# A four-stage streaming encoder on one Trainium2 core: the last two units of a stage and the first two of the next worked token tile by token tile

## The chip, the cores and the metric

One core of one Trainium2 chip runs the whole program as a single launch. The metric is the device time of that launch in microseconds (us); smaller is better. The kernel before takes 1473.82 us (median of 3 runs, 1473.3 to 1475.4).

## The reference, cut to what matters

256 tokens of width 1024 pass through two layers of two blocks each. Every block adds its output to the residual stream `h` and begins with an RMSNorm of `h`, so a block's first matmul needs the block before it to be complete for the tokens it reads:

```python
h = h + even_mixer(rmsnorm(h, ev_norm_mix), ...)      # w_in: 1024x3584, w_out: 1024x1024
h = h + swiglu(rmsnorm(h, ev_norm_ffn), w1, w3, w2)   # 1024x2816 twice, 2816x1024
h = h + conformer_conv(rmsnorm(h, od_norm_mix), ...)  # pw1 1024x2048, conv of 31 taps, pw2 1024x1024
h = h + moe_swiglu(rmsnorm(h, od_norm_ffn), ...)      # router 1024x8, top 2 of 8 experts
return rmsnorm(h, final_norm)
```

All of it is float32.

## The kernel before, in words

The program is written by hand, engine by engine, with semaphores; nothing is scheduled by a planner, so the order of the code in each engine's block is the order of its queue. The 256 tokens are two **token tiles** of 128 rows (`TT` = 2), one token per partition.

Weights come in **units** of 1 MB (128 x 2048 float32). For each unit SP issues a DMA into one of six `raw` slots; ScalarE (ACT) rounds it into `w_hi` (line 321) and VectorE (DVE) writes the rest into `w_lo` (line 326), each with three slots; TensorE (PE) uses it and counts `unit_done`. A float32 product is three matmuls in the float32r type (`three`, lines 1218 to 1220): hi with hi, hi with lo, lo with hi. ACT and DVE make a unit's split two units ahead (`tick`, `AHEAD` = 2).

There are two ways to use a unit. `by_channel` holds weights (128 x 128) still and streams the 256 transposed tokens past them: 2 column blocks x 8 row blocks x 3 = 48 matmuls of 256 columns, into one PSUM bank. `to_stream` holds activations still and streams the weights: 2 x 2 tiles x 2 halves x 3 = 48 matmuls of 512 columns, into four banks, two for each token tile. The last unit of such a stage does token tile 0 first and counts `tile_done` after it.

A **stage border** is where a stage of `to_stream` units (the output projection, the SwiGLU's second half, the second pointwise layer) gives way to the next norm. There are three that the change touches: before the SwiGLU (border 1, at 147 us), before the conformer block (border 2, at 340 us) and before the expert block (border 3, at 467 us). At each: DVE adds PSUM to `h` (`residual`, line 826), ACT sums squares (`squares`, line 548), POOL makes the reciprocal root (lines 462 and 464), DVE writes the normalised `xs` (`norm_rows`, line 811), PE transposes `xs` with 16 matmuls against the identity (`turn_stream`, line 1268), ACT rounds the result into `xT_hi` (line 555) and DVE writes `xT_lo` (`turned_lo`, line 817). Meanwhile PE runs `spin`, matmuls on constants whose result nobody reads (line 1276). In `turn_stream` each PSUM bank collects two row blocks of both token tiles, so no copy can start before the second tile is transposed. At border 3 the transposed rows feed the router (line 1424) in plain float32, and DVE's queue leads from `norm_rows` over line 1047 (memset), 326 (a split), 1056 (`xs_lo`) to line 1059, which copies the router's logits.

Of the kernel before, what the change touches and what calls it, by code (L numbers as in the profile page):

```python
# [7 lines left out]
P = 128  # L8
F32 = mybir.dt.float32
# [4 lines left out]
ALU = mybir.AluOpType  # L14
# [86 lines left out]
def build_program(nc, x, ev_norm_mix, ev_w_in, ev_conv_w, hgrn_lower_bounds, ev_gnorm, ev_w_out,  # L101
# [3 lines left out]
    with ExitStack() as ctx:  # L105
# [234 lines left out]
        def load(sp, k, src, turn=0):  # L340

            if k >= RAW:
                sp.wait_ge(lo_done, RAW * turn + k - RAW + 1)
            sp.dma_start(raw[:, k % RAW, :].rearrange("p (r n) -> p r n", r=src.shape[1]),
                         src).then_inc(landed[k % RAW], 16)

        def cols(w, n0, n):

            return w[:, bass.ds(n0, n)].rearrange("(k p) n -> p k n", p=P)
# [189 lines left out]
        def _(act):  # L539
            def squares(n, p=None):  # L540

                for t in range(TT):
# [5 lines left out]
                    act.activation(xs[:, t, :], h[:, t, :], ACT.Square,  # L548
                                   accum_out=ss[:, t:t + 1]).then_inc(sq_done, 1)

            def turned_hi(n, b0):
# [57 lines left out]

            for j in range(N_OUT):  # L610
# [12 lines left out]
            turned_hi(1, 4)  # L623

# [13 lines left out]
            for m in range(PAIRS // 3 * 3, PAIRS):  # L638
                up_ticks(m)
            for j in range(N_DOWN):  # L640
                tick(U_DOWN + j)

            squares(2)
            turned_hi(2, 0)

# [47 lines left out]
            for j in range(4):  # L693
# [9 lines left out]
                act.activation(act_hi[:, 512 * j:512 * (j + 1)], zz[j % 2], ACT.Copy).then_inc(z_hi, 1)  # L703
            for j in range(N_PW2):
                tick(U_PW2 + j)

            squares(3)
            for j in range(4):
                act.wait_ge(turned, 12 + j + 1)
                act.activation(xTf[:, 2 * j:2 * j + 2, :], ps[:, j, :].rearrange("p (c t) -> p c t", c=2),  # L710
                               ACT.Copy).then_inc(xh_done, 1)
            for t in range(TT):
# [79 lines left out]
        def _(dve):  # L792
# [10 lines left out]

            def norm_rows(n):

                dve.wait_ge(row_in, 16 * (n + 1 + (n >= 3)))
                for t in range(TT):
# [11 lines left out]

            def residual(n, banks, last):  # L820

                for t in range(TT):
# [108 lines left out]
            for j in range(N_OUT - 1):  # L931
# [15 lines left out]
                if j == 1:  # L947
                    for b in range(2):
# [27 lines left out]
            for j in range(N_DOWN - 1):  # L976
                tick(U_DOWN + j)
            residual(1, 4, U_PW1 - 1)

            norm_rows(2)  # L980
            dve.memset(glu[:, :, 0:PAD], 0.0)
            turned_lo(2, 0)
            tick(U_PW1 - 1)

# [57 lines left out]
            dve.wait_ge(bias_added, 2)  # L1042
            residual(2, 4, DENSE - 1)

            norm_rows(3)

# [167 lines left out]
        def _(pe):  # L1214
# [31 lines left out]
            def to_stream(k, j, n, banks):  # L1246
# [13 lines left out]
                ins.then_inc(unit_done, 1)  # L1260

            def turn_stream(n, b0):

# [95 lines left out]
            turn_stream(1, 4)  # L1359
            spin(2, 0)  # L1360

            def up_pair(m, i=0, first=False):
                if not first:
                    pe.wait_ge(up_mul, 3 * i + m - 2)
                by_channel(U_UP + 2 * m, 2 * (m % 3), i, 1 if first and m == 0 else None)
                by_channel(U_UP + 2 * m + 1, 2 * (m % 3) + 1, i)

            for m in range(3):
                up_pair(m, 0, True)
# [5 lines left out]
            pe.wait_ge(up_mul, PAIRS - 2)  # L1375
            for j in range(N_DOWN):
# [4 lines left out]
            turn_stream(2, 0)  # L1381
            for j in range(N_PW1 // 2):
                if j >= 2:
                    pe.wait_ge(glu_done, 2 * (j - 1))
                by_channel(U_PW1 + 2 * j, 4 + 2 * (j % 2), 0, 2 if j == 0 else None)
                by_channel(U_PW1 + 2 * j + 1, 5 + 2 * (j % 2))
# [26 lines left out]
            for j in range(N_PW2):  # L1413
                pe.wait_ge(z_lo, j + 1)
                to_stream(U_PW2 + j, j, N_PW2, 4)

            spin(9, 0)
# [169 lines left out]
```

## Time and profile before

| | |
|---|---|
| runs (3) | 1473.3, 1473.82, 1475.4 us |
| profiled execution, its own time | 1474.48 us |
| its span | 1472.7 us |
| PE busy | 1435.4 us (97%) |
| DVE busy | 1184.8 us (80%) |
| ACT busy | 961.4 us (65%) |
| mean granted TensorE clock | 0.992 of full speed |

The span runs from the first instruction to the last of the profiled execution; its own time holds 1.78 us more. PE is TensorE's matmuls, PEld its weight loads, which are listed as an engine of their own and overlap the matmuls. A matmul's row begins when it may start and its end is modelled, so neighbouring matmuls overlap: what one costs in a stream is the distance from start to start, not its duration.

### The profile page before, as it was taken

The numbers are of one execution on the slowest core, as the hardware profiler recorded it, in microseconds if no ns is written. First come the engines' busy times: TensorE is split into PE (matmuls) and PEld (weight loads), VectorE is DVE, ScalarE is ACT, GpSimd is POOL, SyncE is SP. The second block draws the span as 40 slices with busy tenths as digits, with TensorE's granted clock in tenths as the row PEclk, the third lists the DMA queues.
The fourth block names the chain that finished last, engine by engine and source line by source line (L and its number), as shares of the span: only waits on it lengthen the run. The fifth ranks groups of instructions, "written<-read, shape, count | busy, mean of one in ns | idle before, by whom it ended". The sixth has DMA issues, their size and how long they took to land.

```text
span 1472.7 us, 18631 instructions
## 1 busy us (share of the span) xinstructions
PE 1435.4 (97%) x7580; PEld 1231.6 (84%) x7581; DVE 1184.8 (80%) x946; ACT 961.4 (65%) x799; POOL 102.0 (7%) x125
## 2 busy tenths in 40 slices
PE   7999999999899899999999999999999999999997
PEld 6998999989777788888888888888888888888885
DVE  4776655546975898899899899889989989988996
ACT  5544443435785677777777777777777767777774
POOL 0320000002960000000000000000000000000000
PEclk9999999999999999999999999999999999999999
DMA  9644565554403599999999999999999999999993
GB/s 289 217 138 158 158 190 182 197 184 148 156 17 128 200 359 361 383 362 374 336 352 357 381 376 351 362 350 362 359 383 364 353 360 362 349 366 386 360 361 140
DMA packets 203017, 425.91 MB, mean 289 GB/s; under 512 B 7682, under 2 KB 52866, under 8 KB 202930
## 3 DMA queue, kind: packets, MB, share of 16 engines
q1 hardware_dynamic: 202066, 421.56, 80.5%
q0 software_dynamic: 864, 3.15, 0.6%
q8 instruction: 60, 0.98, 0.3%
q14 instruction: 27, 0.22, 0.0%
HBM read 423.63 MB, written 1.05 MB: 288 GB/s over the span
## 4 chain that ended last, share of the span: by engine, by line
PE 90%; ACT 3%; DVE 2%; POOL 2%; issue 1%; DMA 1%; SPq 0%; POOLq 0%; DVEq 0%; ACTq 0%
PE ps L1218 28%; PE ps L1220 28%; PE ps L1219 28%; PE ps L1523 2%; POOL work L520 2%; ACT diag L681 1%; DMA raw<-in_ev_w_in 1%; PE ps L1292 1%; PE ps L1276 1%; PE ps L1452 1%; ACT xs L660 1%; PE ps L1453 1%; PE ps L1466 0%; PE ps L1467 0%; DVE w_lo L326 0%
## 5 line engine op out<-in xcount | busy, mean ns | idle before, releaser
L326 DVE TENSOR_TENSOR w_lo<-raw,w_hi 128x2048 fp32r<-128x2048 f32 x399 | 914.4, 2294 | 180.5 <-ACT w_hi L321 178.6
L321 ACT ACTIVATE w_hi<-raw 128x2048 fp32r<-128x2048 f32 x399 | 763.9, 1916 | 250.2 <-PE ps L1220 237.8
L1218 PE MATMUL ps<-w_hi,xT_hi 128*128 128x512 f32 (+1 forms) x960 | 373.6, 389 | 1.4 <-DVE xT_lo L1102 1.4
L1220 PE MATMUL ps<-w_hi,xT_lo 128*128 128x512 f32 (+1 forms) x960 | 367.8, 383 | 0.0
L1219 PE MATMUL ps<-w_lo,xT_hi 128*128 128x512 f32 (+1 forms) x960 | 367.1, 382 | 0.0
L1218 PE MATMUL ps<-w_hi,act_hi 128*128 128x512 f32 x600 | 235.4, 392 | 3.0 <-DVE act_lo L1038 1.8
L1219 PE MATMUL ps<-w_lo,act_hi 128*128 128x512 f32 x600 | 234.2, 390 | 0.0
L1220 PE MATMUL ps<-w_hi,act_lo 128*128 128x512 f32 x600 | 234.2, 390 | 0.0
L1218 PEld LDWEIGHTS ps<-w_hi,xT_hi 128*128 128x128 f32 x960 | 180.5, 188 | 36.9 <-DVE w_lo L326 2.3
L1220 PEld LDWEIGHTS ps<-w_hi,xT_lo 128*128 128x128 f32 x960 | 180.4, 188 | 36.1
L1219 PEld LDWEIGHTS ps<-w_lo,xT_hi 128*128 128x128 f32 x960 | 180.7, 188 | 33.4
L1218 PE MATMUL ps<-xT_hi,w_hi 128*128 128x256 f32 x640 | 183.6, 287 | 5.1 <-DVE w_lo L326 2.4
L1219 PE MATMUL ps<-xT_lo,w_hi 128*128 128x256 f32 x640 | 182.4, 285 | 0.0
L1220 PE MATMUL ps<-xT_hi,w_lo 128*128 128x256 f32 x640 | 182.4, 285 | 0.0
L1218 PEld LDWEIGHTS ps<-w_hi,act_hi 128*128 128x128 f32 x600 | 113.1, 188 | 26.4 <-DVE act_lo L1038 2.1
L1220 PEld LDWEIGHTS ps<-w_hi,act_lo 128*128 128x128 f32 x600 | 113.0, 188 | 23.8
L1219 PEld LDWEIGHTS ps<-w_lo,act_hi 128*128 128x128 f32 x600 | 113.1, 189 | 22.7
L1218 PEld LDWEIGHTS ps<-xT_hi,w_hi 128*128 128x128 f32 x640 | 124.3, 194 | 6.3 <-DVE w_lo L326 2.3
L1219 PEld LDWEIGHTS ps<-xT_lo,w_hi 128*128 128x128 f32 x640 | 124.2, 194 | 0.0
L1220 PEld LDWEIGHTS ps<-xT_hi,w_lo 128*128 128x128 f32 x640 | 124.2, 194 | 0.0
L462 POOL TENSOR_SCALAR ms<-ss 128x1 f32<-128x1 f32 x10 | 2.3, 231 | 1228.4 <-ACT xs L548 1228.4
L520 POOL TENSOR_TENSOR work<-work,xs 128x256 f32<-128x256 f32 x67 | 60.2, 913 | 26.2 <-ACT xs L660 23.6
(209 smaller groups left out, 909.2 us busy)
## 6 DMA issues: line engine op xcount, KB each, us to landing
raw<-in_od_moe_w SPq DMA_DIRECT2D x336, 1024.0 KB, 7.1
raw<-in_ev_ffn_w SPq DMA_DIRECT2D x33, 1024.0 KB, 5.3
raw<-in_ev_w_in SPq DMA_DIRECT2D x14, 1024.0 KB, 9.7
raw<-in_od_w_pw SPq DMA_DIRECT2D x12, 1024.0 KB, 5.2
raw<-in_ev_w_out SPq DMA_DIRECT2D x4, 1024.0 KB, 4.8
h<-in_x SPq DMA_DIRECT2D x2, 512.0 KB, 3.9
out<-xs SPq DMA_DIRECT2D x4, 256.0 KB, 2.2
row<-in_ev_norm_mix POOLq DMA_DIRECT2D x1, 512.0 KB, 6.7
```

The lines of the kernel that those rows point to most:

```text
L321: act.activation(hi_unit(k), raw[:, k % RAW, :], ACT.Copy).then_inc(hi_done, 1)
L326: dve.tensor_tensor(lo_unit(k), raw[:, k % RAW, :], hi_unit(k).bitcast(F32), ALU.subtract).then_inc(lo_done, 1)
L520: pool.tensor_tensor(dwc[:, c, :], dwc[:, c, :], prod[:, step % PRODUCTS, :], ALU.add).then_inc(pool_step, 1)
L660: ins = act.activation(prod[:, step % PRODUCTS, :], glu[:, c, tap:tap + T], ACT.Copy, scale=wt)
L681: act.activation(diag[:, n % DIAGS, :], ident, ACT.Copy, scale=vecT[:, c, V_DW + tap:V_DW + tap + 1]).then_inc(diag_ready, 1)
L1218: pe.matmul(into, a_hi, b_hi, start=start, stop=False)
L1219: pe.matmul(into, a_hi, b_lo, start=False, stop=False)
L1220: return pe.matmul(into, a_lo, b_hi, start=False, stop=stop)
L1276: pe.matmul(ps[:, bank, 0:256], ident, cst[:, 0:256], start=True, stop=True)
L1292: ins = pe.matmul(ps[:, 4 + t, P * hd:P * (hd + 1)], a[:, at], b[:, at], start=True, stop=True)
L1452: pe.matmul(to, xs_hi[:, t, ch], which, start=t == 0, stop=False)
L1523: ins = pe.transpose(ps[:, 4, P * b:P * (b + 1)], moe_p[(c - 1) % 2][:, P * b:P * (b + 1)], ident)
```

## The change

On PE, `last_two` takes the place of `to_stream` for the last two units of the three stages: all of token tile 0 for both units, then `tile_done`, then all of tile 1. `unit_done` for the unit before the last now comes 12 matmuls before the end. At borders 1 and 2, `first_pair` replaces the spins, `turn_stream` and the first two `by_channel` units: each token tile is transposed by itself, into PSUM banks of its own, and the two units run as four pieces of one token tile (`by_tokens_of`), in the order unit 1 tile 0, unit 2 tile 0, unit 1 tile 1, unit 2 tile 1. A piece is again 48 matmuls, now of 128 columns each. At border 3 the transposes and the router go tile by tile and the 9 spins are gone. ACT and DVE follow tile by tile; on ACT the split of the next stage's second unit moves between the two tiles' squares.

```diff
-            for b in range(2):
-                pe.wait_ge(yb_lo, b + 1)
-                to_stream(U_OUT + 2 + b, 2 + b, N_OUT, 0)
-            spin(9, 7)
-            turn_stream(1, 4)
-            spin(2, 0)
+            last_two(U_OUT + 2, N_OUT, 0, yb_lo, -1)
+            first_pair(U_UP, 1, 4, 0)
...
+            def by_tokens_of(k, bank, n, t):
+                pe.wait_ge(lo_done, k + 1)
+                for m in range(2):
+                    for c in range(KD):
+                        if m == 0 and c % 4 == 0:
+                            pe.wait_ge(xl_done, 4 * n + 2 * t + c // 4 + 1)
+                        at = slice(256 * c + P * m, 256 * c + P * (m + 1))
+                        xt = slice(T * c + P * t, T * c + P * (t + 1))
+                        ins = three(ps[:, bank, T * m + P * t:T * m + P * (t + 1)], hi_unit(k)[:, at], lo_unit(k)[:, at],
+                                    xT_hi[:, xt], xT_lo[:, xt], c == 0, c == KD - 1)
+                if t == 1:
+                    ins.then_inc(unit_done, 1)
+
+            def first_pair(k, n, b0, bank):
+                turn_tokens(n, b0, 0)
+                by_tokens_of(k, bank, n, 0)
+                turn_tokens(n, b0, 1)
+                by_tokens_of(k + 1, bank + 1, n, 0)
+                by_tokens_of(k, bank, n, 1)
+                by_tokens_of(k + 1, bank + 1, n, 1)
...
-            spin(9, 0)
-            turn_stream(3, 0)
-            pe.wait_ge(res_added, 12)
+            last_two(DENSE - 2, N_PW2, 4, z_lo, 1)
             pe.wait_ge(router_in, 16)
-            for c in range(KD):
-                if c % 2 == 0:
-                    pe.wait_ge(xh_done, 12 + c // 2 + 1)
-                ins = pe.matmul(ps[0:E, 4, 0:T], router[:, c, :], xTf[:, c, :], start=c == 0, stop=c == KD - 1)
+            for t in range(TT):
+                turn_tokens(3, 0, t)
+                for c in range(KD):
+                    if c % 4 == 0:
+                        pe.wait_ge(xh_done, 12 + 2 * t + c // 4 + 1)
+                    ins = pe.matmul(ps[0:E, 4, P * t:P * (t + 1)], router[:, c, :], xTf[:, c, P * t:P * (t + 1)],
+                                    start=c == 0, stop=c == KD - 1)
```

On DVE and ACT (border 1; border 2 is alike, and border 3 has `squares` and the copies tile by tile too):

```diff
-            residual(0, 0, U_UP - 1)
-            norm_rows(1)
-            turned_lo(1, 4)
+            residual(0, 0, U_UP - 1, [0])
+            norm_rows(1, [0])
+            residual(0, 0, U_UP - 1, [1])
+            tile_lo(1, 4, 0)
             tick(U_UP - 1)
+            norm_rows(1, [1])
+            tile_lo(1, 4, 1)
...
-            squares(1)
-            turned_hi(1, 4)
+            squares(1, None, [0])
+            tick(U_UP - 1)
+            tile_hi(1, 4, 0)
+            squares(1, None, [1])
+            tile_hi(1, 4, 1)
```

PE's queue at border 1 before, from the last matmul of the output projection to the first of the SwiGLU (`cst` holds the identity and constants; the operand named first after the arrow is the moving one; sizes are those of the output):

```order
L1220 MATMUL ps<-w_hi,act_lo 128x512
L1276 MATMUL ps<-cst 128x256 x9
L1268 MATMUL ps<-cst,xs 128x128 x16
L1276 MATMUL ps<-cst 128x256 x2
L1218 MATMUL ps<-xT_hi,w_hi 128x256
L1219 MATMUL ps<-xT_lo,w_hi 128x256
```

The same place in the changed kernel:

```order
L1250 MATMUL ps<-w_hi,act_lo 128x512
L1315 MATMUL ps<-cst,xs 128x128 x8
L1248 MATMUL ps<-xT_hi,w_hi 128x128
L1249 MATMUL ps<-xT_lo,w_hi 128x128
L1250 MATMUL ps<-xT_hi,w_lo 128x128
...
L1315 MATMUL ps<-cst,xs 128x128 x8
```

The 11 spins are gone; eight transposes, then 48 matmuls of 128 columns, then the other eight transposes, and 144 more matmuls of 128 columns follow where 96 of 256 columns stood.

DVE's queue at border 1 before, with the semaphores that a row waits for (line 826 is the residual, 811 the norm):

```order
L826 TENSOR_TENSOR h<-h,ps 128x512 [waits tile_done]
L826 TENSOR_TENSOR h<-h,ps 128x512
L826 TENSOR_TENSOR h<-h,ps 128x512 [waits unit_done]
L826 TENSOR_TENSOR h<-h,ps 128x512
L811 SCALAR_TENSOR_TENSOR xs<-h,rstd,row 128x512 [waits rstd_ready,row_in]
```

And in the changed kernel (851 is the residual, 830 the norm, 842 writes `xT_lo`, 326 is the split of the second unit):

```order
L851 TENSOR_TENSOR h<-h,ps 128x512 [waits tile_done]
L851 TENSOR_TENSOR h<-h,ps 128x512
L830 SCALAR_TENSOR_TENSOR xs<-h,rstd,row 128x512 [waits rstd_ready,row_in]
L830 SCALAR_TENSOR_TENSOR xs<-h,rstd,row 128x512
L851 TENSOR_TENSOR h<-h,ps 128x512 [waits unit_done]
L851 TENSOR_TENSOR h<-h,ps 128x512
L842 TENSOR_TENSOR xT_lo<-ps,xT_hi 128x4x128 [waits xh_done] x2
L326 TENSOR_TENSOR w_lo<-raw,w_hi 128x2048 [waits hi_done]
L830 SCALAR_TENSOR_TENSOR xs<-h,rstd,row 128x512 [waits rstd_ready,row_in]
```

The norm of tile 0 now stands ahead of the residual of tile 1, and tile 0's `xT_lo` and a weight split stand ahead of the norm of tile 1.

## Rows read from the trace of the kernel before

**Rows 1.** The page: engine busy times, the chain by engine, ACT's weight split.
```profile
PE 1435.4 (97%) x7580; PEld 1231.6 (84%) x7581; DVE 1184.8 (80%) x946; ACT 961.4 (65%) x799; POOL 102.0 (7%) x125
...
PE 90%; ACT 3%; DVE 2%; POOL 2%; issue 1%; DMA 1%; SPq 0%; POOLq 0%; DVEq 0%; ACTq 0%
...
L321 ACT ACTIVATE w_hi<-raw 128x2048 fp32r<-128x2048 f32 x399 | 763.9, 1916 | 250.2 <-PE ps L1220 237.8
```

**Rows 2.** Timeline of PE at border 1: start us, duration us, instructions (merged).
```profile
147.04 4.05 PE L1276 MATMUL ps<-cst 128*128 128x256 f32 x18
150.93 1.91 PE L1268 MATMUL ps<-cst,xs 128*128 128x128 f32 x16
...
153.69 0.36 PE L1218 MATMUL ps<-xT_hi,w_hi 128*128 128x256 f32 x1
```

**Rows 3.** Timeline of DVE, POOL and ACT at border 1.
```profile
144.52 1.28 DVE L826 TENSOR_TENSOR h<-h,ps 128x512 f32<-128x512 f32 x2 [4.66 <-PE ps L1220]
147.24 1.28 DVE L826 TENSOR_TENSOR h<-h,ps 128x512 f32<-128x512 f32 x2 [1.44 <-PE ps L1220]
...
147.43 0.57 POOL L464 TENSOR_TENSOR rstd<-ms,mhalf 128x1 f32<-128x1 f32 x1
...
148.56 1.06 ACT L548 ACTIVATE xs<-h 128x1024 f32<-128x1024 f32 x1 [1.57 <-DVE h L826]
...
150.65 1.42 DVE L811 SCALAR_TENSOR_TENSOR xs<-h,rstd,row 128x512 f32<-128x512 f32 x2 [0.80 <-POOL rstd L464]
152.85 2.48 DVE L817 TENSOR_TENSOR xT_lo<-ps,xT_hi 128x512 fp32r<-128x512 f32 x4 [0.78 <-ACT xT_hi L555]
155.25 4.48 DVE L326 TENSOR_TENSOR w_lo<-raw,w_hi 128x2048 fp32r<-128x2048 f32 x2
```

**Rows 4.** Timeline of PE at border 2: first spins, first matmul of the next stage.
```profile
340.34 4.04 PE L1276 MATMUL ps<-cst 128*128 128x256 f32 x18
...
346.99 0.36 PE L1218 MATMUL ps<-xT_hi,w_hi 128*128 128x256 f32 x1 [0.85 <-DVE xT_lo L817]
```

**Rows 5.** Timeline of PE: second and 96th matmul of border 1's first two units.
```profile
153.88 0.28 PE L1219 MATMUL ps<-xT_lo,w_hi 128*128 128x256 f32 x1
...
165.15 0.28 PE L1220 MATMUL ps<-xT_hi,w_lo 128*128 128x256 f32 x1
```

**Rows 6.** Timeline of PE's weight loads as 512-column float32r matmuls begin after a wait.
```profile
136.02 0.19 PEld L1218 LDWEIGHTS ps<-w_hi,act_hi 128*128 128x128 f32 x1 [1.43 <-DVE act_lo L950]
136.13 0.19 PEld L1219 LDWEIGHTS ps<-w_lo,act_hi 128*128 128x128 f32 x1
```

**Rows 7.** Timeline of weight loads of the 8-column matmuls of lines 1434 to 1439.
```profile
479.80 0.30 PEld L1434 LDWEIGHTS ps<-msk,cst 128*128 128x128 f32 x2 [1.35 <-DVE msk L1072]
480.02 0.30 PEld L1435 LDWEIGHTS ps<-msk,cst 128*128 128x128 f32 x2
...
482.37 0.55 PEld L1439 LDWEIGHTS ps<-msk,cst 128*128 128x128 f32 x2
```

**Rows 8.** Busy time by stretch; PEclk is the granted TensorE clock.
```profile
core 0: us, PE busy (x) PEld busy (x) DVE busy (x) ACT busy (x) POOL busy (x), PEclk, DMA share, GB/s
...
482.40:486.00 3.60, 3.60 (x19) 3.60 (x19) 1.93 (x10) 0.60 (x1) 0.00 (x0) 0.53 0.00 0
```

**Rows 9.** Timeline: 8 plain float32 matmuls of 128 columns, two records each.
```profile
94.92 1.95 PE L1292 MATMUL ps<-xs 128*128 128x128 f32 x16
```

**Rows 10.** Timeline of ACT, DVE and PE behind border 3.
```profile
468.51 1.06 ACT L548 ACTIVATE xs<-h 128x1024 f32<-128x1024 f32 x1 [1.50 <-DVE h L826]
...
470.61 1.42 DVE L811 SCALAR_TENSOR_TENSOR xs<-h,rstd,row 128x512 f32<-128x512 f32 x2 [0.81 <-POOL rstd L464]
...
475.55 2.35 DVE L1056 TENSOR_TENSOR act_lo<-xs,act_hi 128x1024 fp32r<-128x1024 f32 x2
477.82 0.17 DVE L1059 COPY lg<-ps 128x16 f32<-128x16 f32 x1
...
477.08 0.29 PE L1429 MATMUL ps<-cst,lgT 8*128 8x8 f32 x2
```

More of the change, by code:

```diff
@@ L345, in load, with tile_cols @@
                          src).then_inc(landed[k % RAW], 16)
+        def tile_cols(xT, part, t):
+            return xT[:, 4 * T * part:4 * T * (part + 1)].rearrange("p (c t s) -> p c t s", c=4, t=TT)[:, :, t, :]
         def cols(w, n0, n):
@@ L539, in _, with squares @@
         def _(act):
-            def squares(n, p=None):
-                for t in range(TT):
+            def squares(n, p=None, tiles=range(TT)):
+                for t in tiles:
                     ready, value = (x_in[t], 16) if n == 0 else (res_added, 4 * (n - 1) + 2 * (t + 1))
@@ L549, in squares, with tile_hi @@
                                    accum_out=ss[:, t:t + 1]).then_inc(sq_done, 1)
+            def tile_hi(n, b0, t):
+                for part in range(2):
+                    act.wait_ge(turned, 4 * n + 2 * t + part + 1)
+                    act.activation(tile_cols(xT_hi, part, t), ps[:, b0 + 2 * t + part, :].rearrange("p (c s) -> p c s", c=4),
+                                   ACT.Copy).then_inc(xh_done, 1)
             def turned_hi(n, b0):
@@ L608, in _ @@
                                    ACT.Copy).then_inc(cross_copied, 1)
-            for j in range(N_OUT):
+            for j in range(N_OUT - 1):
                 tick(U_OUT + j)
@@ L639, in _ @@
                 up_ticks(m)
-            for j in range(N_DOWN):
+            for j in range(N_DOWN - 1):
                 tick(U_DOWN + j)
-            squares(2)
-            turned_hi(2, 0)
+            squares(2, None, [0])
+            tick(U_PW1 - 1)
+            tile_hi(2, 0, 0)
+            squares(2, None, [1])
+            tile_hi(2, 0, 1)
             made = [0]
@@ L703, in _ @@
                 act.activation(act_hi[:, 512 * j:512 * (j + 1)], zz[j % 2], ACT.Copy).then_inc(z_hi, 1)
-            for j in range(N_PW2):
+            for j in range(N_PW2 - 1):
                 tick(U_PW2 + j)
[L707 to L711, printed above, removed]
+            for t in range(TT):
+                squares(3, None, [t])
+                if t == 0:
+                    tick(DENSE - 1)
+                for part in range(2):
+                    act.wait_ge(turned, 12 + 2 * t + part + 1)
+                    act.activation(xTf[:, 4 * part:4 * (part + 1), P * t:P * (t + 1)],
+                                   ps[:, 2 * t + part, :].rearrange("p (c s) -> p c s", c=4), ACT.Copy).then_inc(xh_done, 1)
             for t in range(TT):
@@ L802, in tick, with norm_rows @@
                 split_lo(dve, k + AHEAD)
-            def norm_rows(n):
+            def norm_rows(n, tiles=range(TT)):
                 dve.wait_ge(row_in, 16 * (n + 1 + (n >= 3)))
-                for t in range(TT):
+                for t in tiles:
                     dve.wait_ge(rstd_ready, 2 * n + t + 1)
@@ L818, in turned_lo, with tile_lo, residual @@
                                       xT_hi[:, 512 * j:512 * (j + 1)].bitcast(F32), ALU.subtract).then_inc(xl_done, 1)
-            def residual(n, banks, last):
-                for t in range(TT):
+            def tile_lo(n, b0, t):
+                for part in range(2):
+                    dve.wait_ge(xh_done, 4 * n + 2 * t + part + 1)
+                    dve.tensor_tensor(tile_cols(xT_lo, part, t), ps[:, b0 + 2 * t + part, :].rearrange("p (c s) -> p c s", c=4),
+                                      tile_cols(xT_hi, part, t).bitcast(F32), ALU.subtract).then_inc(xl_done, 1)
+            def residual(n, banks, last, tiles=range(TT)):
+                for t in tiles:
                     dve.wait_ge(*((tile_done, n + 1) if t == 0 else (unit_done, last + 1)))
@@ L977, in _ @@
                 tick(U_DOWN + j)
-            residual(1, 4, U_PW1 - 1)
-            norm_rows(2)
+            residual(1, 4, U_PW1 - 1, [0])
+            norm_rows(2, [0])
+            residual(1, 4, U_PW1 - 1, [1])
+            tile_lo(2, 0, 0)
+            tick(U_PW1 - 1)
+            norm_rows(2, [1])
+            tile_lo(2, 0, 1)
             dve.memset(glu[:, :, 0:PAD], 0.0)
-            turned_lo(2, 0)
-            tick(U_PW1 - 1)
             def conv_taps(start, n=None):
@@ L1042, in _ @@
             dve.wait_ge(bias_added, 2)
-            residual(2, 4, DENSE - 1)
-            norm_rows(3)
+            residual(2, 4, DENSE - 1, [0])
+            norm_rows(3, [0])
+            residual(2, 4, DENSE - 1, [1])
+            norm_rows(3, [1])
             dve.memset(ps[:, 6:8, :], 0.0).then_inc(moe_ready, 1)
@@ L1260, in to_stream, with last_two @@
                 ins.then_inc(unit_done, 1)
+            def last_two(k0, n, banks, ready, offset):
+                for t in range(TT):
+                    for k, j in ((k0, n - 2), (k0 + 1, n - 1)):
+                        if t == 0:
+                            pe.wait_ge(ready, j + offset)
+                            pe.wait_ge(lo_done, k + 1)
+                        for r in range(2):
+                            at = slice(T * (2 * j + r) + P * t, T * (2 * j + r) + P * (t + 1))
+                            for half in range(2):
+                                wt = slice(D * r + 512 * half, D * r + 512 * (half + 1))
+                                ins = three(ps[:, banks + 2 * t + half, :], act_hi[:, at], act_lo[:, at],
+                                            hi_unit(k)[:, wt], lo_unit(k)[:, wt], False, j == n - 1 and r == 1)
+                        if t == 1:
+                            ins.then_inc(unit_done, 1)
+                        elif j == n - 1:
+                            ins.then_inc(tile_done, 1)
@@ L1364, in up_pair @@
                     pe.wait_ge(up_mul, 3 * i + m - 2)
-                by_channel(U_UP + 2 * m, 2 * (m % 3), i, 1 if first and m == 0 else None)
+                by_channel(U_UP + 2 * m, 2 * (m % 3), i)
                 by_channel(U_UP + 2 * m + 1, 2 * (m % 3) + 1, i)
-            for m in range(3):
+            for m in range(1, 3):
                 up_pair(m, 0, True)
@@ L1375, in _ @@
             pe.wait_ge(up_mul, PAIRS - 2)
-            for j in range(N_DOWN):
+            for j in range(N_DOWN - 2):
                 pe.wait_ge(up_lo, j + 1)
                 to_stream(U_DOWN + j, j, N_DOWN, 4)
-            spin(9, 0)
-            turn_stream(2, 0)
-            for j in range(N_PW1 // 2):
+            last_two(U_PW1 - 2, N_DOWN, 4, up_lo, 1)
+            first_pair(U_PW1, 2, 0, 4)
+            for j in range(1, N_PW1 // 2):
                 if j >= 2:
                     pe.wait_ge(glu_done, 2 * (j - 1))
-                by_channel(U_PW1 + 2 * j, 4 + 2 * (j % 2), 0, 2 if j == 0 else None)
+                by_channel(U_PW1 + 2 * j, 4 + 2 * (j % 2))
                 by_channel(U_PW1 + 2 * j + 1, 5 + 2 * (j % 2))
```

15 lines of the change are left out of this document (13 added, 2 removed).

## The prediction

> **What bounds the kernel now.** I read the page first: PE is busy for 97% of the span and makes 90% of the chain that ended last [rows 1], so a saving on another engine counts only where PE waits for it, and an extra microsecond of PE counts in full almost everywhere. Then I read the timelines at the borders, PE's first. At border 1 the projection's last matmul is followed at 147.04 us by spins, then transposes, then spins, and the next stage's first real matmul is at 153.69 [rows 2]: 6.65 us in which PE does only 16 useful transposes. At border 2 it is 340.34 to 346.99, again 6.65 us [rows 4]. The spins hide the wait, so PE's busy share does not show it. The timelines of the other engines show what it consists of: residual of tile 1, squares, reciprocal root, norm, transposes, `xT_hi`, `xT_lo`, one after the other [rows 3]. This is what the change attacks. What it pays with shows only in the starts of single matmuls: the work moved into the gap is cut into matmuls of 128 columns, and there are twice as many.
>
> **The gap.** E is the end of the stage's matmuls, 147.04 in the trace. Tile 0 of both last units is now complete after 24 of 48 matmuls instead of 36. Twelve such matmuls are 147.24 - 144.52 = 2.72 us (the two residuals' starts [rows 3]), so the residual of tile 0 starts at 144.52 - 2.72 = 141.8. From that residual to the end of the reciprocal root it took 148.00 - 144.52 = 3.48 us, and a tile's norm takes 1.42 [rows 3]: tile 0 is normalised at 146.7, before E. So its transposes can run at E itself. ACT's inserted split costs nothing here: it needs the unit before the last, done at E - 2.7, takes 1.92 us [rows 1] and ends before the transposes do; without that cover it would push `xT_hi` back by what sticks out. The binding chain after E is DVE's: residual of tile 1 at E + 0.20 (147.24), 1.28 us, then `xT_lo` of tile 0, which stands behind it in the queue, 2.48 / 4 = 0.62 for the first half, and 0.22 until PE starts (152.85 + 0.62 against 153.69) [rows 2, 3]. **First real matmul at E + 2.3** instead of E + 6.65: 4.3 us gained at each of borders 1 and 2.
>
> **The pair.** Before, the two units are 96 matmuls of 256 columns. From the second at 153.88 to the 96th at 165.15 are 94 steps, 0.120 us each [rows 5]; 96 x 0.120 = 11.5 us, so from E to the end of the pair it was 18.2 us. Now they are 192 matmuls of 128 columns. No row shows a float32r matmul of 128 columns, so its price p is bounded:
>
> - From below: matmuls here cost 0.120 us at 256 columns and 2.72 / 12 = 0.227 at 512 [rows 3, 5], so 256 columns of streaming are 0.107; 128 columns by streaming alone would be 0.120 - 0.053 = 0.066.
> - From above: a plain float32 matmul of 128 columns runs as two records; 8 of them take 1.95 us [rows 9], about 0.112 a record and 0.224 a matmul.
> - What decides between them is the weight load, which every one of these matmuls has. After a wait, the first load and the second are 136.13 - 136.02 = 0.11 us apart [rows 6]: the first matmul cannot start until its own weights are in, and only then is there room for the next. And matmuls of a mere 8 columns, with two loads of 128 x 128 each, step by 480.02 - 479.80 = 0.22 us, 0.11 a load [rows 7]. So a 128 x 128 load of four-byte weights takes 0.11 us however little is streamed; 256 columns just cover it, 128 do not.
>
> I take **p = 0.112**, the load's rate, which also the 128-column records show [rows 9]; 0.107 to 0.120 remains open around it (the streaming time of 256 columns, and the whole step at 256 columns with its overhead).
>
> Here a rule of the Trainium skill speaks against my price. "TensorE: Matmul & The Clock Gate", section "Back-to-back issue gap", gives about 81 ns for a matmul of 128 columns in a sustained stream of load and matmul pairs. By that, the 192 matmuls would take an estimated 15.6 us. The same page, section "LDWEIGHTS (loading the stationary operand)", has a load take its column count over 1.2 GHz, 107 ns for 128; the 0.11 us of the loads here agrees with that second rule, and I let the measured loads decide.
>
> **The sum for a border.** E + 2.3; 48 matmuls, 5.4 us; the other 8 transposes, 0.9 us (16 in 1.91 us [rows 2], 0.11 each); 144 matmuls, 16.1 us: E + 24.7 against E + 18.2, **6.5 us slower**. The waits inside are covered: tile 1's norm on DVE follows the second half of `xT_lo` and a split (4.48 / 2 = 2.24 us [rows 3]) and is done by E + 6.4, while PE reaches its transposes at E + 7.6; the split of the second unit ends by E + 5.0 and is needed at E + 8.5. If that cover were gone (p small), PE would wait for tile 1's norm. The next units need splits that wait for `unit_done` of the pair: the third unit's split needs only the stage before, the fourth's the pair's first unit, which is done 5.4 us before the pair's end, and a unit's splits take 1.92 + 2.24 us. Before, the distance was much the same. Behind border 2 the convolution starts from the first pair's result on all engines, so it moves by the whole 6.5 us. POOL's next row load is issued after tile 1's norm, a microsecond later, and is needed only at the next border; SP's weight loads run ahead of the splits and gain slack. Neither costs anything.
>
> **Border 3.** The first units there are not touched; only the router's way is shortened. But before the change, the transposed logits were ready soon after 477.08, and DVE took them up at 477.82, directly from `xs_lo` [rows 10]: DVE's queue decides, not the router. DVE after E does the same work as before, except tile 0's norm, which used to lie in its wait for tile 1's root. So the 3.9 us of spins are removed at no gain. On ACT the copies of tile 0 now stand ahead of the squares of tile 1: tile 0's second copy ends about E + 1.7, while the squares started at 468.51, E + 1.5 [rows 10]. **+0.25 us.** Bounds: after small matmuls and waits the granted clock is 0.53 for the 3.6 us from 482.40 [rows 8], which costs the gathers there up to half of them, 1.8 us. With fewer spins this may miss the gathers or come twice: -1.8 to +2 us.
>
> **Sum.** 6.5 + 6.5 + 0.25 = 13.2 us. The profiled execution took 1474.48 us, 0.66 above the median; added to it 1487.7, added to the median of 1473.82 **1487.0 us**, +0.9%.
>
> **The rivals.**
>
> - *Not slower: loads hide.* The weight load of one matmul runs beside the stream of the one before, and if it hid further, p would be 0.066. For it: in a stream the loads do lie beside the matmuls. Against it: the 8-column rows show that loads in a row cannot follow each other faster than 0.11 [rows 7]. The point from which it decides is 2.3 + 0.9 + 192 p = 18.2, p = 0.078. At 0.066 DVE's queue holds the second tile (its second norm half is written at E + 6.4), the pair ends at E + 16.4, 1.8 us are gained per border: 1473.82 - 3.6 + 0.25 = 1470.5. Chance 0.05. With p between this and 0.09 the time stays within 3 us of the old one, and I give that 0.05. The skill's 81 ns from the section cited above lies there: by that page an estimated 1475.
> - *Much slower: double price.* If 128-column float32r matmuls run as plain float32 does, or if the half-filled stream lets the clock fall, p is about 0.22. For the second: at the granted clock of 0.53 (the lower level, 1.2 GHz), two loads take 0.55 us from first to last instead of 0.30 [rows 7, 8], 0.22 a load or more. Against the first: all float32r matmuls here show one record; against the second: loads and streams go on without idle time, and the low clock followed idle stretches. Then 2.3 + 0.9 + 42.2 = 45.4 us, 27 us more per border: 1528. Chance 0.10.
> - *The change does not do what it says*, since tile 0 is not ready at E. For this its chain would have to be over 0.3 us later than worked out; each such microsecond costs one per border and stays inside the range.
>
> **How the numbers follow.** The forecast has a chance of 0.80. Its own range: p from 0.107 to 0.120 is -1.9 to +3.1 us over 384 matmuls, border 3 -1.8 to +2, the start of the chain half a microsecond each way at both borders, the runs' own spread of 1 to 2 us: 1482 to 1496 with the ends rounded outward. With 0.20 outside I keep that as the range. Below 0.2%, 3 us, a measurement of this kernel cannot be told from no change. Slower 0.91 (forecast, double price, and a little of the middle case), same 0.06, faster 0.03.
>
> **What would show it.** Right: at both borders the first matmul some 2.3 us after the last of the stage, then starts 0.11 us apart, and the pair's end near E + 24.7; DVE's logits copy no earlier after E than before. Wrong: starts 0.07 to 0.08 apart (the first rival), 0.22 apart or a granted clock near 0.5 in the pair (the second), or PE waiting between the pieces for tile 1.

## The result: slower by 2.2%, more than twice the loss forecast

The changed kernel took 1506.5 us (median of 4 runs, 1503.4 to 1509.0), the kernel before 1474.6 in the same comparison (1473.3 to 1476.0): a ratio of 1.0217, 95% interval 1.0194 to 1.0240, so +32 us where +13 was forecast, above the stated range of 1482 to 1496 us. The profiled execution is the 1509.0 one (span 1507.1). Its page, the rows that answer to [rows 1]; PE has 150 more records and 30 us more busy time:

```profile
PE 1465.2 (97%) x7730; PEld 1264.0 (84%) x7731; DVE 1185.1 (79%) x946; ACT 961.7 (64%) x799; POOL 107.4 (7%) x125
...
PE 90%; ACT 2%; DVE 2%; POOL 2%; issue 1%; DMA 1%; SPq 0%; POOLq 0%; DVEq 0%; ACTq 0%
...
L321 ACT ACTIVATE w_hi<-raw 128x2048 fp32r<-128x2048 f32 x399 | 763.9, 1916 | 243.1 <-PE ps L1250 231.1
```

Border 1, the timeline of PE (start, duration, instructions), answering to [rows 2, 5]. The stage's last matmul is followed at E = 144.29 by the transposes of tile 0:

```profile
144.29 1.03 PE L1315 MATMUL ps<-cst,xs 128*128 128x128 f32 x8
146.52 0.30 PE L1248 MATMUL ps<-xT_hi,w_hi 128*128 128x128 f32 x1 [1.20 <-DVE xT_lo L842]
146.66 0.28 PE L1249 MATMUL ps<-xT_lo,w_hi 128*128 128x128 f32 x1
146.77 0.27 PE L1250 MATMUL ps<-xT_hi,w_lo 128*128 128x128 f32 x1
146.88 0.28 PE L1248 MATMUL ps<-xT_hi,w_hi 128*128 128x128 f32 x1
...
149.28 0.41 PE L1250 MATMUL ps<-xT_hi,w_lo 128*128 128x128 f32 x1
149.49 0.41 PE L1248 MATMUL ps<-xT_hi,w_hi 128*128 128x128 f32 x1
...
186.95 0.52 PE L1248 MATMUL ps<-xT_hi,w_hi 128*128 128x256 f32 x1
```

The first narrow matmul is at E + 2.23, and the starts are 0.11 us apart. From 149 on, some 2.4 us after the narrow matmuls had begun, they are 0.21 apart, and the next pair begins only at 186.95: E + 42.7. The busy time by stretch at the two borders says why; the first column behind the engines is the granted clock (1.00 is 2.4 GHz, 0.50 is 1.2 GHz):

```profile
core 0: us, PE busy (x) PEld busy (x) DVE busy (x) ACT busy (x) POOL busy (x), PEclk, DMA share, GB/s
144.00:147.00 3.00, 1.80 (x15) 1.46 (x14) 2.55 (x6) 2.08 (x4) 0.00 (x0) 1.00 0.00 0
147.00:150.00 3.00, 3.00 (x25) 3.00 (x24) 2.22 (x2) 0.05 (x1) 2.63 (x2) 0.82 0.00 0
...
155.00:185.00 30.00, 30.00 (x143) 30.00 (x142) 5.97 (x4) 5.39 (x5) 0.00 (x0) 0.50 0.19 56
...
190.00:200.00 10.00, 10.00 (x86) 10.00 (x85) 4.58 (x2) 2.95 (x3) 0.00 (x0) 1.00 0.34 107
...
368.00:377.00 9.00, 9.00 (x45) 9.00 (x44) 2.51 (x5) 1.40 (x3) 1.44 (x3) 0.50 0.51 175
...
378.00:393.00 15.00, 15.00 (x136) 15.00 (x136) 4.58 (x2) 3.82 (x4) 0.00 (x0) 1.00 0.20 71
```

At border 1 the clock is at its lower level from 149 on, through the whole rest of the pair, and 3 us into the 256-column matmuls that follow at 186.95 (the stretch from 189 to 190 has 0.56, the next 1.00). At border 2 it is down for some 10 us and comes back inside the pair. In both, PE is busy all the time: the busy share shows nothing of it. Border 2 in the timeline, answering to [rows 4]: E = 363.36, the same idle 1.20 us, first matmul at E + 2.23, pair's end at 392.78, E + 29.4; the transposes of tile 1 stand between the first narrow quarter and the other three:

```profile
363.36 1.03 PE L1315 MATMUL ps<-cst,xs 128*128 128x128 f32 x8
365.59 0.30 PE L1248 MATMUL ps<-xT_hi,w_hi 128*128 128x128 f32 x1 [1.20 <-DVE xT_lo L842]
...
374.24 1.93 PE L1315 MATMUL ps<-cst,xs 128*128 128x128 f32 x8
...
392.78 0.33 PE L1248 MATMUL ps<-xT_hi,w_hi 128*128 128x256 f32 x1
```

Tile 1 on the way there, border 1, the timeline of POOL and DVE:

```profile
141.68 0.18 POOL L466 TENSOR_SCALAR ms<-ss 128x1 f32<-128x1 f32 x1 [12.11 <-ACT xs L552]
...
147.13 2.09 POOL L466 TENSOR_SCALAR ms<-ss 128x1 f32<-128x1 f32 x1 [4.61 <-ACT xs L552]
...
149.95 1.41 DVE L830 SCALAR_TENSOR_TENSOR xs<-h,rstd,row 128x512 f32<-128x512 f32 x2 [0.78 <-POOL rstd L468]
```

Tile 1's norm is done at E + 7.07, not at the E + 6.4 of the prediction: it waits for POOL, whose first instruction is listed with 2.09 us for tile 1 against 0.18 for tile 0. At full clock PE reaches tile 1's transposes at E + 7.6 (the first experiment below), so this cost nothing, but the cover was 0.5 us and not 1.2.

Border 3, the timeline of DVE, answering to [rows 10]: with E = 499.96 the logits copy follows at E + 10.99, directly from `xs_lo`; before it was 10.83.

```profile
508.68 2.35 DVE L1086 TENSOR_TENSOR act_lo<-xs,act_hi 128x1024 fp32r<-128x1024 f32 x2
510.95 0.17 DVE L1089 COPY lg<-ps 128x16 f32<-128x16 f32 x1
```

The kernel before needed 18.2 us from E to the pair's end at either border (the next pair begins at 165.27 and at 358.57). Against that, E to the pair's end took 24.4 us more at border 1 and 11.2 more at border 2, 35.6 us together; the profiled time is 34.5 us above that of before (1509.0 against 1474.5). How much of them is the narrow stream at full clock, and why the clock fell and stayed down, the trace alone doesn't tell: before the pair there is both something new (1.2 us of idle) and something gone (the spins), and the pair itself is new.

### The profile page after: what moved, and what is told of

Read it like the earlier page. It is cut to its first block, busy times and chain, and to the rows that moved or that the text cites. A ratio compares the mean times of both kernels' runs of the same rounds, so it can differ in the third digit from the quotient of the medians.

```text
span 1507.1 us, 18940 instructions
## 1 busy us (share of the span) xinstructions
PE 1465.2 (97%) x7730; PEld 1264.0 (84%) x7731; DVE 1185.1 (79%) x946; ACT 961.7 (64%) x799; POOL 107.4 (7%) x125
## 4 chain that ended last, share of the span: by engine, by line
PE 90%; ACT 2%; DVE 2%; POOL 2%; issue 1%; DMA 1%; SPq 0%; POOLq 0%; DVEq 0%; ACTq 0%
PE ps L1248 28%; PE ps L1250 28%; PE ps L1249 28%; PE ps L1598 2%; POOL work L524 2%; ACT diag L697 1%; DMA raw<-in_ev_w_in 1%; PE ps L1373 1%; PE ps L1527 1%; PE ps L1528 1%; ACT xs L676 1%; PE ps L1542 0%; PE ps L1541 0%; DVE w_lo L326 0%; PE ps L1467 0%
## 5 line engine op out<-in xcount | busy, mean ns | idle before, releaser
L1248 PE MATMUL ps<-xT_hi,w_hi 128*128 128x256 f32 (+1 forms) x704 | 210.0, 298 | 5.8 <-DVE xT_lo L842 2.4
L1249 PE MATMUL ps<-xT_lo,w_hi 128*128 128x256 f32 (+1 forms) x704 | 208.7, 296 | 0.0
L1250 PE MATMUL ps<-xT_hi,w_lo 128*128 128x256 f32 (+1 forms) x704 | 208.5, 296 | 0.0
L1248 PEld LDWEIGHTS ps<-xT_hi,w_hi 128*128 128x128 f32 x704 | 145.5, 207 | 7.2 <-issue 3.3
L1249 PEld LDWEIGHTS ps<-xT_lo,w_hi 128*128 128x128 f32 x704 | 145.8, 207 | 0.0
L1250 PEld LDWEIGHTS ps<-xT_hi,w_lo 128*128 128x128 f32 x704 | 145.6, 207 | 0.0
L466 POOL TENSOR_SCALAR ms<-ss 128x1 f32<-128x1 f32 x10 | 6.1, 610 | 1252.2 <-ACT xs L552 1252.2
```

The lines of the kernel that those rows point to most:

```text
L1248: pe.matmul(into, a_hi, b_hi, start=start, stop=False)
L1249: pe.matmul(into, a_hi, b_lo, start=False, stop=False)
L1250: return pe.matmul(into, a_lo, b_hi, start=False, stop=stop)
```

## The experiments

Two theories came first. **A**: the stream of 128-column matmuls itself lets the clock fall. **B**: the idle 1.2 us ahead of it does, which the spins used to fill. The first four kernels were built to tell them apart.

**Fill the gap** (the changed kernel; line in `first_pair`):

```diff
                 turn_tokens(n, b0, 0)
+                spin(3, b0 + 3)
                 by_tokens_of(k, bank, n, 0)
```

> The changed kernel with three spins (dummy float32 matmuls of 256 columns) put back between the transposes of tile 0 and the first narrow matmul at borders 1 and 2, so that TensorE no longer idles 1.2 us there. Nothing of the result changes. Theory A (the stream of 128-column matmuls itself lets the granted clock fall): the clock falls in the pair all the same, steps of 0.213 us, 1503 to 1511 us. Theory B (the idle 1.2 us ahead of the pair makes the clock fall): the pair keeps 0.111 us a step at both borders, 1486 to 1489 us.

Measured: 1485.97 us (1484.65 to 1487.04), ratio 1.0085 [1.0068, 1.0102]. The timeline of PE at border 1, with no idle time, and the busy time by stretch:

```profile
144.26 1.03 PE L1315 MATMUL ps<-cst,xs 128*128 128x128 f32 x8
145.13 1.46 PE L1358 MATMUL ps<-cst 128*128 128x256 f32 x6
146.50 0.30 PE L1248 MATMUL ps<-xT_hi,w_hi 128*128 128x128 f32 x1
...
168.81 0.33 PE L1248 MATMUL ps<-xT_hi,w_hi 128*128 128x256 f32 x1
```

By stretch:

```profile
147.00:168.00 21.00, 21.00 (x191) 21.00 (x190) 9.06 (x7) 5.30 (x6) 3.23 (x3) 1.00 0.39 126
...
347.00:368.00 21.00, 21.00 (x191) 21.00 (x190) 9.34 (x8) 6.08 (x5) 3.00 (x3) 1.00 0.37 126
```

Three spins of 0.45 us, done while PE waited anyway, give 20.5 us back. The clock stays at 1.00 through both pairs; the first ends at 168.81, E + 24.55, the second at E + 24.54. Theory A falls; the median stands at the lower end of B's range. Against this kernel the changed one spends 18.1 us more at border 1 (42.66 - 24.55) and 4.9 at border 2 (29.42 - 24.54).

**Spins among the narrow matmuls** (the changed kernel, in `by_tokens_of`):

```diff
+                        if c % 4 == 3:
+                            spin(1, (bank // 4) * 4 + 3)
```

> The changed kernel with one spin of 256 columns (0.43 us at full clock) after every fourth step of the three-matmul group, so after every 12 narrow matmuls: 16 spins, 6.9 us, in each narrow pair. Nothing of the result changes. Theory A, if the spins make up for the narrow stream: the granted clock stays at 1.00 through both pairs, steps of 0.111 us, and the time is 1474.6 + 13 + 2 x 6.9 = 1501 us; if so few are not enough, the clock still falls and the spins come on top, 1515 to 1535 us. Theory B: the idle stretch ahead is still there, the clock falls as in the changed kernel, 1515 to 1535 us.

Measured: 1525.6 us (1524.4 to 1527.9), ratio 1.0356 [1.0339, 1.0373]. The busy time by stretch:

```profile
148.00:182.00 34.00, 34.00 (x272) 33.13 (x273) 12.90 (x11) 8.20 (x9) 3.23 (x3) 1.00 0.35 109
...
359.00:408.00 49.00, 49.00 (x205) 46.45 (x203) 6.60 (x6) 6.19 (x5) 0.61 (x1) 0.50 0.22 74
```

The idle stretch ahead was 1.20 us at border 1 and 1.19 at border 2; behind the first the clock held, behind the second it was down from 357 to 411, to the pair's end at 408.6 and 2.8 us into the next pair's 256-column matmuls. Both theories allowed 1515 to 1535, so this run doesn't part them. It shows that the clock does not always fall behind this idle stretch (here with spins among the narrow matmuls, in the kernel with a block below without), and that at border 2 single spins scattered among the narrow matmuls did not bring it back.

**First pair wide** (the changed kernel, with the last units by tiles and border 3 as changed):

```diff
                 turn_tokens(n, b0, 0)
-                by_tokens_of(k, bank, n, 0)
+                spin(8, b0 + 3)
                 turn_tokens(n, b0, 1)
-                by_tokens_of(k + 1, bank + 1, n, 0)
-                by_tokens_of(k, bank, n, 1)
-                by_tokens_of(k + 1, bank + 1, n, 1)
+                spin(2, bank)
+                by_channel(k, bank, 0, n)
+                by_channel(k + 1, bank + 1)
```

Not shown: DVE's split of the second unit moves behind tile 1's `xT_lo`, and `by_channel` waits for the copies of tile 1.

> The changed kernel, but the first pair behind borders 1 and 2 is computed with matmuls of 256 columns as before, after both tiles' transposes, with spins (8 and 2) in the waits; the two last units by tiles and border 3 stay as changed. Nothing of the result changes. Theory A and theory B with the price of the narrow pair as the whole loss: the clock holds in the pair, first matmul of the pair about 6.6 us after the last of the stage as before, 1473 to 1477 us. If another part of the change carries a loss (last units by tiles, border 3): above 1478 us.

Measured: 1474.59 us (1472.45 to 1476.08), ratio 1.0004 [0.9995, 1.0014]. The other parts of the change cost nothing that can be measured; what it loses, it loses by the narrow pair and what stands before it.

**A narrow pair without a gap** (the kernel before, only the tenth pair of the up stage in 192 matmuls of 128 columns; `narrow`, not shown, does one unit, tile 0 first and then tile 1):

```diff
-            for m in range(PAIRS // 3 * 3, PAIRS):
-                up_pair(m)
+            m = PAIRS // 3 * 3
+            pe.wait_ge(up_mul, m - 2)
+            narrow(U_UP + 2 * m, 2 * (m % 3))
+            narrow(U_UP + 2 * m + 1, 2 * (m % 3) + 1)
+            up_pair(m + 1)
```

> The kernel before, with a single pair in the middle of the SwiGLU up stage (the tenth) computed in 192 matmuls of 128 columns; there are no transposes and no idle time around it. Nothing of the result changes. Theory A: the clock falls inside this pair or soon behind it, and the loss is more than 192 x 0.111 - 11.5 = 9.8 us: 1488 to 1505 us. Theory B: clock 1.00 throughout, loss 9.8 us, 1483 to 1486 us.

Measured: 1483.5 us (1482.7 to 1484.3), ratio 1.0064 [1.0047, 1.0081]: 9.5 us, the price of the narrow pair at full clock. The stretch by windows:

```profile
256.00:276.00 20.00, 20.00 (x182) 20.00 (x180) 5.96 (x4) 4.83 (x4) 0.00 (x0) 1.00 0.46 154
```

Theory B stood, but it said nothing on how long a fall lasts. Three more theories on that. **C**: 256-column matmuls bring the clock back in some 4 us, 128-column ones keep it down. **D**: it stays down for long whatever follows. **E**: a narrow pair recovers as fast as a wide one. The next two kernels have the same idle stretches in the middle of the up stage, ahead of wide and of narrow pairs (the wide one is shown):

```diff
             for m in range(PAIRS // 3 * 3, PAIRS):
-                up_pair(m)
+                pe.wait_ge(up_mul, m)
+                by_channel(U_UP + 2 * m, 2 * (m % 3))
+                by_channel(U_UP + 2 * m + 1, 2 * (m % 3) + 1)
```

**Idle, then wide:**

> The kernel before; TensorE waits ahead of the last two pairs of the SwiGLU up stage for the product of the pair just ended, so that it idles there twice, an estimated 2 to 3 us each; the pairs stay at 256 columns. Nothing of the result changes. Theory C (an idle stretch lets the clock fall, 256-column matmuls bring it back within about 4 us, and 128-column ones keep it down): 4 to 6 us of idle and at most 2.5 us for each fall, 1478 to 1485 us, no low stretch longer than 6 us there. Theory D (whatever follows, the clock stays down for tens of us behind such an idle stretch): 1490 us or more.

Measured: 1474.89 us (1473.75 to 1478.64), ratio 1.0010 [1.0000, 1.0019]. **Idle, then narrow** (`narrow` in place of `by_channel`):

> The same two idle stretches as in the kernel with idle time ahead of 256-column pairs, and both pairs in 128-column matmuls. Nothing of the result changes. At full clock 2 x 9.8 us for the narrow pairs and 4 to 6 us of idle: 1498 to 1501 us. Theory C: the clock falls behind at least one of the two and stays down for 10 us or more of that pair, 1506 to 1540 us. Theory E (the narrow pair recovers as fast as the wide one, and the border's long fall has another cause): low stretches of at most 6 us, 1498 to 1505 us.

Measured: 1514.45 us, ratio 1.0311 [1.0257, 1.0365]; three of its runs took 1513.6 to 1514.5, one 1532.6. The idle stretches came out shorter than expected, 0.87 and 0.78 us in both kernels. In the profiled execution of the wide one no fall followed either. In the narrow one, the timeline of PE and the busy time by stretch:

```profile
279.36 0.33 PE L1218 MATMUL ps<-xT_hi,w_hi 128*128 128x128 f32 x1 [0.78 <-DVE work L965]
```

By stretch:

```profile
257.00:278.00 21.00, 21.00 (x189) 21.00 (x189) 5.28 (x3) 4.83 (x4) 0.00 (x0) 1.00 0.42 148
...
283.00:322.00 39.00, 39.00 (x177) 38.32 (x177) 4.77 (x4) 4.69 (x4) 0.00 (x0) 0.50 0.16 55
322.00:326.00 4.00, 4.00 (x19) 3.31 (x18) 2.29 (x1) 0.14 (x1) 0.00 (x0) 0.98 0.16 15
```

Behind the first gap (0.87 us) the narrow pair kept 1.00; behind the second (0.78 us) the clock fell at 281 and stayed down to the pair's end at 318.7, and for some 3.4 us of the 512-column matmuls of the next stage. E falls. Ahead of the first gap stood 256-column matmuls, ahead of the second the narrow tenth pair; that 43 us of narrow matmuls without a gap would have kept the clock is not shown, as the longest such stream at 1.00 with neither a gap nor spins inside it was some 22 us. An estimate from the runs: 1474.3 + 2 x 9.5 for the two pairs + 1.65 of idle = 1495, and a whole pair at the lower clock adds 192 x 0.102 = 19.6. One such pair makes 1514.6, as three runs have it, and two make 1534, near the 1532.6 of the fourth. Since the wide kernel had no fall here, it could not speak on C or D. The next one can.

**Wide pair, spins left out** (the kernel of the wide first pair without `spin(8, b0 + 3)` and `spin(2, bank)`):

> The changed kernel with the first pair of borders 1 and 2 at 256 columns behind both tiles' transposes, and without the spins between, so that the waits of 3.6 and 1 us at these borders are idle. Nothing of the result changes. Theory C: the clock may fall at both borders but is back within about 6 us, 1474 to 1481 us. Theory D: low for tens of us, 1495 us or more.

Measured: 1477.88 us (1476.81 to 1480.85), ratio 1.0033 [1.0019, 1.0046]. Timeline of PE and busy time by stretch:

```profile
150.14 1.32 PE L1315 MATMUL ps<-cst,xs 128*128 128x128 f32 x8 [3.53 <-DVE xs L830]
152.30 0.55 PE L1248 MATMUL ps<-xT_hi,w_hi 128*128 128x256 f32 x1 [0.84 <-DVE xT_lo L842]
```

By stretch:

```profile
152.00:155.00 3.00, 2.70 (x13) 2.73 (x13) 3.00 (x4) 1.89 (x2) 0.00 (x0) 0.50 0.51 175
155.00:157.00 2.00, 2.00 (x17) 2.00 (x17) 2.00 (x2) 0.00 (x0) 0.00 (x0) 0.95 0.35 47
...
347.00:349.00 2.00, 2.00 (x9) 2.00 (x10) 2.00 (x2) 1.55 (x1) 0.00 (x0) 0.50 0.82 254
349.00:352.00 3.00, 3.00 (x25) 3.00 (x24) 3.00 (x3) 0.00 (x0) 0.00 (x0) 0.87 0.28 69
```

With 4.4 us idle at each border, nearly four times as much as in the changed kernel, the clock fell at both, but it was back some 3 us after the wide pair had begun, and the whole loss is 3.5 us. D falls.

**A block of wide work inside the narrow pair** (the changed kernel, in `first_pair`):

```diff
                 turn_tokens(n, b0, 1)
+                spin(16, (bank // 4) * 4 + 3)
                 by_tokens_of(k + 1, bank + 1, n, 0)
```

> The changed kernel with a block of 16 spins of 256 columns (7.2 us at full clock) behind the transposes of tile 1 at borders 1 and 2, so after the first quarter of the narrow pair; the idle 1.2 us ahead stays. Nothing of the result changes. Theory C (an idle stretch lets the clock fall, matmuls of 256 columns bring it back in some 4 us, 128-column float32r ones keep it down): where the clock fell it is back before the block ends, and the other three quarters of the pair step by 0.111 us; 1486 + 2 x (about 4 us at half clock ahead of the block + 7.2 us of block + some 3 us for its slow start) = 1506 to 1514 us. If the clock does not depend on what follows and comes back at its own time: part of the last three quarters at 0.213 us as in the changed kernel, 1520 to 1550 us.

Measured: 1508.3 us (1504.4 to 1509.9), ratio 1.0234 [1.0214, 1.0254], within theory C's range. At border 1 the clock did not fall this time, though the idle stretch was 1.20 us and the first narrow quarter that of the changed kernel; at border 2 it fell at 357. Timeline of PE and busy time by stretch there:

```profile
364.20 8.58 PE L1358 MATMUL ps<-cst 128*128 128x256 f32 x32
```

By stretch:

```profile
357.00:364.00 7.00, 7.00 (x36) 7.00 (x35) 1.55 (x3) 0.41 (x1) 1.34 (x3) 0.50 0.68 225
364.00:367.00 3.00, 3.00 (x9) 2.46 (x9) 1.77 (x4) 2.58 (x3) 0.00 (x0) 0.50 0.02 5
367.00:373.00 6.00, 6.00 (x30) 5.26 (x30) 2.16 (x1) 0.00 (x0) 0.00 (x0) 0.98 0.41 144
373.00:389.00 16.00, 16.00 (x145) 16.00 (x145) 2.29 (x1) 3.35 (x3) 0.00 (x0) 1.00 0.08 16
```

From 357 to the end of the first narrow quarter the clock is at 0.50; 3 us into the block it is back, and the narrow matmuls behind it hold it. This trace alone does not show that the block did it: the fall lasted 10 us, as long as the one at border 2 of the changed kernel, which ended with no block. The run times speak for the block. The two blocks cost an estimated 14.4 us (32 spins of 0.45), so 1486.0 + 14.4 = 1500.4 without a fall; the four runs lost 4 to 10 us more, where those of the changed kernel lost 17 to 23 against 1486.0. As a cure the block costs as much as it saves.

**One spin instead of three** (the changed kernel with `spin(1, b0 + 3)` where the first experiment had three):

> The changed kernel with one spin (0.45 us) put back behind the transposes of tile 0 at borders 1 and 2, so that an estimated 0.75 us of idle is left there instead of 1.2. Nothing of the result changes. If the fall hangs on how much of the gap is idle, and 0.75 us is little enough: 1485 to 1489 us as with three spins. If any idle stretch ahead of the narrow pair can do it, as 0.78 us did once of two times in the middle of the up stage: a fall at one border or both, 1495 to 1512 us.

Measured: 1486.5 us (1485.0 to 1487.4), ratio 1.0085 [1.0068, 1.0102]. The timeline of PE at border 1:

```profile
149.54 0.30 PE L1248 MATMUL ps<-xT_hi,w_hi 128*128 128x128 f32 x1 [0.76 <-DVE xT_lo L842]
```

Idle stretches of 0.76 us remained at both borders, the clock is at 1.00 through both pairs, and no run shows the loss: here 0.45 us of cover was enough. In the middle of the up stage the clock fell behind 0.78 us and not behind 0.87, so the length alone does not decide. A spin shortens the idle time and also puts 256-column work ahead of the pair; no run here parts the two.

**More spins in the kernel before.** Its own profile has falls in or behind idle stretches of PE, at 25, 100, 397 and 445 us. Spins were put into these stretches and one more: 2 behind the transposes of the vectors, 4 behind the scores near 97 us, 2 ahead of the last two output units, 13 ahead of the taps, 4 ahead of the second pointwise stage, as in

```diff
                 if 4 <= k <= 11:
                     score(k - 4)
+                if k == 10:
+                    spin(4, 6)
```

> The kernel before with spins in idle stretches behind which its clock falls: 2 behind the transposes of the vectors (23 us), 4 behind the scores at 97 us, 2 ahead of the last two output units (135 us), 13 ahead of the taps on TensorE (394 us), 4 ahead of the second pointwise stage (442 us). Nothing of the result changes. In the profiled run of before the falls at 25, 100, 400 and 444 us lasted some 3 to 4 us each while TensorE worked, at half the clock: up to 7 us to be had, but profiles differ in which of them fall. Theory C: 1467 to 1473 us. If the spins delay what follows, or the falls cost nothing there: 1474 to 1478 us.

Measured: 1469.7 us (1468.2 to 1471.4), ratio 0.9971 [0.9960, 0.9982]: 0.3% faster than the kernel before, and so faster than both. The kernel before, busy time by stretch behind the scores and inside the second pointwise stage:

```profile
100.00:103.00 3.00, 3.00 (x16) 3.00 (x16) 1.91 (x1) 1.05 (x1) 0.00 (x0) 0.51 0.10 30
...
445.00:448.00 3.00, 3.00 (x8) 2.31 (x7) 1.25 (x2) 2.94 (x6) 0.00 (x0) 0.50 0.26 89
```

The same places with the spins:

```profile
97.00:104.00 7.00, 6.96 (x57) 6.55 (x57) 3.39 (x3) 2.93 (x4) 0.89 (x1) 1.00 0.42 127
...
444.00:449.00 5.00, 5.00 (x23) 4.13 (x22) 3.70 (x3) 3.88 (x3) 0.00 (x0) 1.00 0.00 0
```

## Why the prediction was right in direction and wrong in size

- **The gap: right.** E + 2.3 was forecast and 2.23 measured at both borders; DVE's `xT_lo` of tile 0 ends the wait, as said. The trade is therefore the one described: 4.4 us won, a pair of twice as many matmuls paid.
- **The price of a narrow matmul: right, at full clock.** 0.112 was taken, 0.111 measured (146.66, 146.77, 146.88). The rival "not slower: loads hide" falls with that. The Trainium skill's 81 ns for 128 columns ("TensorE: Matmul & The Clock Gate", section "Back-to-back issue gap") does not hold for these pairs of load and matmul; the 107 ns that its rule gives for the load (section "LDWEIGHTS (loading the stationary operand)") is near.
- **The sum for a border: right where the clock holds.** The gap-filled kernel needs E + 24.55 where 24.7 was forecast, and takes 1486.0 us, 1.0 below the forecast. PE waits nowhere between the pieces for tile 1, though tile 1's norm came 0.7 us later than worked out.
- **Border 3: the copy of the logits moved by 0.16 us, 0.25 forecast**; DVE decides there.
- **The step that failed** is the argument by which "much slower: double price" got a chance of only 0.10: "loads and streams go on without idle time, and the low clock followed idle stretches". Its second half was right and speaks against the forecast. The change takes the spins out and leaves PE idle for 1.2 us directly ahead of the pair; that idle time follows from the prediction's own rows (transposes done by E + 1, first matmul at E + 2.3), but it was counted only as time, not as something behind which the clock may fall. Nor does the rival's cause hold as worded: the half-filled stream did not let the clock fall where no gap stood ahead of it. What the narrow stream did was to go on at a clock that had fallen, at 0.21 us a matmul instead of 0.11: for 38 and 10 us in the changed kernel's pairs, 37 and 52 us in two experiments, where 256-column matmuls, or 512-column ones, had it back some 3 us after they began. The double price came for 38 of the 40 us of one pair and 10 of the 27 us of the other, so the time ended between the forecast and the rival's 1528.
- **The term that was missing** is 20.5 us: the changed kernel's 1506.5 less 1486.0 with three spins in the gap.

Shown by the runs: with the gap at the borders filled, the clock does not fall in the narrow pair and the 20 us are back; a single narrow pair in the middle of a stage, without a gap, keeps the clock; and behind a fall the clock was back 2.8 to 3.4 us after 256- or 512-column matmuls had begun, at five places in four kernels. Not shown: whether the idle time itself lets the clock fall or the lack of 256-column work ahead of the pair. Left open: why the clock fell behind the same stretch of 1.2 us at some borders and not at others, and why the fall at border 2 of the changed kernel ended inside the narrow pair after 10 us while the falls of 38, 37 and 52 us lasted to the pair's end. It ended 3.4 us after the transposes of tile 1 had begun, but at border 1 the same transposes, at 154.61, changed nothing. The 1532.6 us run of the idle-then-narrow kernel has no trace.

## What to carry to other kernels

Work that is moved into a gap at the same number of weight loads per piece is not moved for free: 128 columns at 0.111 us against 256 at 0.120 mean that doing tile 0 early saves next to nothing of the time that tile 1 needs later, so the cut lost 6.35 us a border even with the gap 4.4 us shorter. Spins that fill a wait are part of the timing of what stands behind them: who removes them prices the idle time left over twice, as waiting and as a lower clock, and asks what the engine does next, as that decides whether the fall costs 2 us (wide work, 3.5 us at two borders) or 18 (the narrow pair at border 1). And the granted clock by stretch belongs among the views read first, since a PE at half its clock is shown as 100% busy.

## What was unexpected of the hardware

- TensorE at 100% busy and 0.50 of its clock for 38 us on end (149 to 187 us of the changed kernel), with 128-column float32r matmuls and a weight load each, and back at 1.00 some 3 us after 256-column ones had begun. The Trainium skill ("TensorE: Matmul & The Clock Gate", section "HAM oscillation — how this bites in real kernels") has a kernel in which waits of some 3 to 5 us between short runs of matmuls let the clock fall again and again. The falls here agree with that in kind, but the idle stretches were shorter, 1.20 us at both borders of the changed kernel.
- At the lower clock a 256-column matmul steps by 0.21 us, as a 128-column one does (187.27, 187.48 and 187.70 us of the changed kernel); at the full clock it is 0.120 against 0.111. So at the lower clock the narrow pair, with twice as many matmuls, takes twice as long as a wide one.
- The same narrow stream holds the full clock where no gap stands ahead of it: 21 us at 1.00 at both borders of the gap-filled kernel, 20 us in the middle of the up stage.
- 0.45 us of dummy work in a wait, at each of two borders, is worth 20 us of run time (1506.5 against 1486.5).
